# The compression weights' loads in a four-layer plus two-layer transformer kernel: from ScalarE's DMA queue to the queue of the weight panels

**Profiler page.** How to read it: one execution, slowest core, us unless ns; L and a number is a source line. 1 busy time by engine, 2 the same in 40 slices (tenths; PEclk the granted TensorE clock), 3 DMA queues, 4 the chain that set the end, 5 groups by cost and what they waited for, 6 DMA issues and landing times.

```text
span 1637.3 us, 29738 instructions
## 1 busy us (share of the span) xinstructions
PE 1545.4 (94%) x12064; PEld 1437.9 (88%) x12064; DVE 1163.3 (71%) x2067; ACT 870.3 (53%) x1737; POOL 277.5 (17%) x267
## 2 busy tenths in 40 slices
PE   7999879999999988999889999999898999999986
PEld 6878879888999988789789889899898989999986
DVE  6795784577667886456956688776875589776874
ACT  4765564455647433456654236666354335666453
POOL 2122120122212113011222110122012111112011
PEclk9998989999999999999999899999999899999998
DMA  8423456443445422054249355434448455443541
GB/s 203 129 78 70 123 152 150 112 105 109 125 157 158 149 82 74 26 129 129 78 111 183 104 130 156 128 117 139 165 155 173 121 129 155 130 129 105 205 136 52
DMA packets 258225, 207.09 MB, mean 126 GB/s; under 512 B 76862, under 2 KB 250769, under 8 KB 257962
## 3 DMA queue, kind: packets, MB, share of 16 engines
q1 hardware_dynamic: 249322, 200.80, 43.9%
q10 hardware_dynamic: 8768, 4.40, 1.7%
HBM read 204.14 MB, written 1.05 MB: 125 GB/s over the span
## 4 chain that ended last, share of the span: by engine, by line
PE 62%; DVE 20%; ACT 7%; DMA 3%; issue 3%; SPq 2%; POOL 1%; ACTq 0%; POOLq 0%; DVEq 0%
PE psum L948 59%; DVE weights_lo L1827 8%; ACT weights_hi L1395 3%; PE psum L1104 3%; DMA weights<-in_b_w_in 2%; SPq L902 2%; DVE arena L1997 1%; DVE neg_max L2163 1%; ACT normed_hi L1496 1%; DVE residual L1964 1%; DVE arena L2002 1%; DMA weights<-in_w_in 1%; ACT squares L1494 1%; DVE arena L1841 1%; DVE squares L2159 1%
## 5 line engine op out<-in xcount | busy, mean ns | idle before, releaser
L948 PE MATMUL psum<-normed_hi,weights_hi 128*128 128x272 f32 (+1 forms) x2000 | 599.8, 300 | 16.1 <-DVE weights_lo L1827 12.5
L948 PE MATMUL psum<-normed_hi,weights_lo 128*128 128x272 f32 (+1 forms) x2000 | 576.7, 288 | 0.0
L948 PE MATMUL psum<-normed_lo,weights_hi 128*128 128x272 f32 (+1 forms) x2000 | 576.6, 288 | 0.0
L1827 DVE TENSOR_TENSOR weights_lo<-weights,weights_hi 128x1024 fp32r<-128x1024 f32 (+1 forms) x374 | 460.2, 1271 | 87.8 <-ACT weights_hi L1395 87.0
L1395 ACT CAST weights_hi<-weights 128x1024 fp32r<-128x1024 f32 (+1 forms) x374 | 373.6, 1039 | 139.6 <-PE psum L948 68.3
L948 PEld LDWEIGHTS psum<-normed_hi,weights_hi 128*128 128x128 f32 x2000 | 385.1, 193 | 32.5 <-issue 25.5
L948 PEld LDWEIGHTS psum<-normed_lo,weights_hi 128*128 128x128 f32 x2000 | 384.8, 192 | 1.7
L948 PEld LDWEIGHTS psum<-normed_hi,weights_lo 128*128 128x128 f32 x2000 | 384.7, 192 | 0.0
L948 PE MATMUL psum<-arena_rounded,weights_hi 128*128 128x256 f32 (+1 forms) x1536 | 292.6, 292 | 14.8 <-DVE arena L1997 8.4
L948 PE MATMUL psum<-arena 128*64 128x128 f32 (+15 forms) x2104 | 252.8, 312 | 13.2 <-DVE arena L2400 11.4
L948 PEld LDWEIGHTS psum<-arena_rounded,weights_hi 128*128 128x128 f32 x1536 | 245.0, 194 | 19.4 <-DVE arena L1997 8.8
(11 more groups left out here) (271 smaller groups left out, 1814.5 us busy)
## 6 DMA issues: line engine op xcount, KB each, us to landing
weights<-in_w_in SPq DMA_DIRECT2D x56, 1024.0 KB, 5.4
weights<-in_b_w_in SPq DMA_DIRECT2D x32, 1024.0 KB, 9.3
weights<-in_c_w_in SPq DMA_DIRECT2D x16, 1024.0 KB, 5.6
weights<-in_a_w_in SPq DMA_DIRECT2D x12, 1024.0 KB, 5.1
weights<-in_w_up SPq DMA_DIRECT2D x12, 1024.0 KB, 5.1
weights<-in_w_in SPq DMA_DIRECT2D x34, 256.0 KB, 4.6
weights<-in_a_w_in SPq DMA_DIRECT2D x32, 256.0 KB, 4.6
weights<-in_a_w_out SPq DMA_DIRECT2D x8, 1024.0 KB, 5.3
```

The costliest lines, as they stand in the source:

```text
L948: return do.matmul(out, lhsT, rhs, start=start, stop=stop, skip_group_check=True)
L1827: do.tensor_tensor(lo(p)[:, c, :], raw(p)[:, c, :], hi(p)[:, c, :].bitcast(F32), ALU.subtract) \
```

**Starting point.**

- median of 3 runs: 1634.73 us (1633.45 to 1634.84)
- profiled execution: own time, span: 1640.24 us, 1637.3 us
- granted TensorE clock, mean: 0.97
- TensorE busy (matmuls): 1545.4 us, 94%
- VectorE, ScalarE, GpSimd busy: 71%, 53%, 17%
- DMA moved: 207.09 MB, mean 126 GB/s
- chain that ended last, by engine: PE 62%, DVE 20%, ACT 7%, DMA 3%, issue 3%, SPq 2%

**Computes.**

```python
def compress(kv, pe, w1, w2):
    S = kv.shape[1]
    nc = (S - CMP_LEN) // CMP_STRIDE + 1
    idx = np.arange(nc)[:, None] * CMP_STRIDE + np.arange(CMP_LEN)[None, :]
    blocks = kv[:, idx] + pe[None, None, :, None, :]
    hid = jax.nn.gelu(jnp.einsum('bnlgd,ldf->bngf', blocks, w1))
    return jnp.einsum('bngf,fd->bngd', hid, w2)

for i in range(DEPTH_2):                     # the second kind, two layers
    z = rmsnorm_2(x, norm_g[i]) @ w_in[i]    # 1024 x N_IN, split into queries, keys, values, gates
    ...
    kc = compress(c_kc.reshape(grp), cmp_pe_k[i], cmp_w1_k[i], cmp_w2_k[i])
    vc = compress(c_vc.reshape(grp), cmp_pe_v[i], cmp_w1_v[i], cmp_w2_v[i])
    ...
```

**Modification.** Each layer of the second kind began with two DMA issues in ScalarE's program, 1 MB each, for `w1` of the keys and of the values. These go. SyncE's program now issues them: the keys' behind the load of the panel of `a_q` groups 0 and 1, the values' behind that of groups 2 and 3, after a wait for the last addition to the residual of the layer before.

```diff
@@ sync_program
+            def compression(lay, kv):
+
+                sp.wait_ge(added, A1.out[7].key if lay is S0 else S0.ples[7].key)
+                do.dma_start(lay.cmp_w1[lay.half[kv]],
+                             io["cmp_w1_v_2" if kv else "cmp_w1_k_2"][lay.i].rearrange("l d f -> d l f")) \
+                    .then_inc(*cmp_w1_in.mark(lay.name, kv))
+
@@ sync_program, for t in range(NSLOT, len(panels))
                     if t == lay.out[0].panel.at:
                         per_layer(lay)
                 load(t)
+                for lay in (S0, S1):
+                    if t in (lay.a_q[0].panel.at, lay.a_q[2].panel.at):
+                        compression(lay, t - lay.a_q[0].panel.at)
@@ scalar_program, second_layer
                 second_steps.update(cubic=cubic, dots=dots, mean=mean, cut=cut)
-                for kv in range(2):
-                    do.dma_start(lay.cmp_w1[lay.half[kv]],
-                                 io["cmp_w1_v_2" if kv else "cmp_w1_k_2"][lay.i].rearrange("l d f -> d l f")) \
-                        .then_inc(*cmp_w1_in.mark(name, kv))
                 for g in lay.lead:
```

**Effect.** The kernel needs nearly the same time, 0.40% more.

| | before | after |
|---|---|---|
| median, same session | 1634.78 us (6 runs) | 1640.72 us (6 runs, 1638.48 to 1647.51) |
| ratio | 1 | 1.0040, 95% interval 1.0022 to 1.0058 |
| profiled execution: own time, span | 1640.24, 1637.3 us | 1639.68, 1637.0 us |
| mean granted clock | 0.970 | 0.971 |

The change makes the kernel slower by 0.4%, some 6.5 us by the ratio (5.9 us by the medians). The two profiled executions have the same span all the same: the execution of before that was traced took 5 us more than the median of its kernel. So the parts are compared here, and a second trace of each kernel is among the experiments.

The account below looks back on a forecast made before the run. The prediction took TensorE to bound the kernel (62% of the chain that ended last). It summed 1634.7 - 4.2 (earlier TensorE) - 0.3 (clock) = 1630.2 us, between 1626.5 and 1635.5 us.

Parts of the forecast that it names:

- The gain: Heads of both second-kind layers: without the issues on ScalarE, TensorE moves up by 2.6 + 1.6 = 4.2 us.
- The step that failed: From about 855 us: early panels come sooner without the 2 MB, leaving the panels' queue room later; no cost counted.
- The way to the other side: Keys' 1 MB delays panel of queries 2 and 3 about 5 us per layer: some 1640 us; slower: chance 0.11.
- The clock term: From 855 to 865 us, clock 0.83: a shorter standstill may shorten the low clock too, estimated gain 0.3 us.

**Why the prediction was wrong.**

The prediction was 1630.2 us, 4.5 us faster; the kernel became some 6.5 us slower (ratio 1.0040, 1.0022 to 1.0058) and took 1640.72 us.

**The main cause** is where the values' compression weights now stand: 1 MB is issued ahead of the first panel of the first branch's keys, with the keys' 1 MB just before it. In the first of the two layers that panel lands 12.3 and 14.1 us after its issue in two traces of the changed kernel, against 5.3 us in a trace of before. ScalarE and VectorE cut each panel into its high and low part in program order, and VectorE's last window step, which builds inputs of the compression's products, stands behind the cut of this one, so TensorE waits 2.1 to 2.2 us for windows in each layer, and 0.9 to 2.3 us for ScalarE's copies. With only that one issue moved behind the panel the kernel took 1628.57 us, 0.9964 of before (0.9952 to 0.9976), and the panel landed in 6.9 us. With all loads left as changed and only the window step moved ahead of the cut it took 1634.61 us, level with before (0.9992, 0.9976 to 1.0007), though the panel was as late.

**The gain was forecast rightly.** The prediction took 2.6 + 1.6 = 4.2 us out of TensorE's standstills of 3.3 and 2.4 us, by taking the two issues off ScalarE (the gaps it read were 2.66 and 1.68 us, which make 4.3). ScalarE's idle time before its cut is gone after the change. With the values' weights moved out of the way, TensorE's waits at the starts of the two layers fell from 6.4 us in the second trace of before to 1.9 us. It was there, and it was spent again.

**The step that failed** was "the early panels should come sooner without the 2 MB beside them, so that the queue should have room for it later", and with it the sum, which had no term for the 2 MB in their new place. The first half holds: from 855 to 865 us the DMA share fell from 1.26 to 0.70, and three narrow loads there land after 2.2 to 3.5 us instead of 10.9 to 12.4 us. The second half was not worked out from rows. By an estimate a panel feeds TensorE for about 5.8 us (48 matmuls at 0.12 us), and in the second trace of before the first panel of keys landed after 5.3 us, so a panel has little to spare. Where it landed after 6.9 us ScalarE did not wait for it; at 12.3 and 14.1 us it waited 4.1 and 5.8 us. The room comes only behind that panel, with the compression's products (DMA share 0.01 from 905 to 915 us in the changed kernel), and the weights were put ahead of it. I did not go through VectorE's order up to the products, which would have shown what else stands behind its cut. What it cost is seen against the run with the values' weights behind the panel: waits of TensorE 8.0 against 1.9 us, and the two layers' beginnings 185.8 against 170.5 us.

**The way to the other side** that the prediction gave was the right kind with the wrong issue. It had the keys' weights delay the panel of queries 2 and 3, by 5 us in each layer, 1640 us in all. That panel was indeed late, landing 8.9 and 11.4 us after its issue against 5.4 us in the second trace of before. But with the keys' weights left exactly there and only the values' moved it landed after 7.5 us and the kernel was faster than before. So the keys' placement costs nothing that matters; the values' weights, issued 0.4 us behind that panel and 5 us ahead of the next, do. That the total was near is luck.

**The clock term had the wrong sign.** The prediction took off 0.3 us for less time at the lower clock. From 855 to 865 us the clock did rise from 0.83 to 1.00. But TensorE's new standstill comes right ahead of the compression's products, where the clock falls in any case: from 895 to 905 and from 905 to 915 us it was 0.85 and 0.81 in the second trace of before, 0.54 and 0.50 in the second trace of the changed kernel. In that trace the mean clock of the stretch around the first layer's start is 0.89 against 0.94, and over both layers the lower clock is worth up to 6.6 us more than before, the waits themselves 1.6 us. With only the window step moved ahead of the cut the waits came down by 3.9 us and what the clock costs at most by 5.2 us, against the second trace of the changed kernel and with the same matmuls. So a shorter standstill went with less time at 1.2 GHz; how the one leads to the other is read from traces side by side, one of each run, and not shown. The Trainium skill, "TensorE: Matmul & The Clock Gate", Part 1, has the gate set by how busy TensorE has lately been. By that rule a standstill can cost more than its own length, and these traces agree.

**What stays open** is how the loss splits between waits and clock in a typical execution: against the second trace of before, the two traces of the changed kernel have +0.8 and +1.6 us of waits, and +1.1 and +6.6 us of clock, around the starts of the two layers. The first of them shows only 1.6 us of the 6.5 us there.

**What to carry to other kernels.**

A load moved within a stream of panels pushes back every panel behind it; ask for each of these panels when its cut is due, and what else the cutting engines do behind that cut, even work that doesn't use the panel. Put such a load behind the last panel that is due before a stretch without panels, not ahead of it: here one place in the queue was worth 12 us (1640.72 against 1628.57 us). Taking an issue off a busy engine's program can be a gain of its own (4 us here), and it is kept only if the bytes find a place where no panel is close.

**What the runs showed of the hardware.**

- Another queue doesn't shield a panel. With the weights issued from ScalarE's queue 4 and 7 us ahead of it, a panel on SyncE's queue took 13.8 us to land and the values' weights 20.1 us; with all on SyncE's queue (the changed kernel) the values' weights took 15.0 and 16.8 us and the panel behind them 12.3 and 14.1 us, in two traces.
- A load issued right behind a panel delays it too: with the values' weights issued 0.4 us behind the panel of queries 2 and 3 this panel took 8.9 and 11.4 us, without them 7.5 us.
- An issue of 1 MB in pieces of 512 bytes can hold its engine long: 3.44 us on ScalarE in the second trace of before (1.77 us in the second layer) and 3.99 us with the two issues later in ScalarE's program, where that of the keys' weights just before took 0.65 us in both.
- Two executions of the same kernel differed by 5.4 us over the first 813 us, with a mean granted clock of 0.97 and 0.98, and two of the changed kernel by 5.0 us: a single trace of each kernel could not have shown the 6.5 us of this change.
